# A hint on the branch back in the two loops of expert steps

### What does this kernel compute?

```python
# one layer, 2048 prompt rows and 32 rows of a running stream, D = 1024
m = hybrid_mixer(x)                       # x @ w_in, two convolution/recurrence branches, @ w_out
x = layer_norm(ALPHA * x + m)
# top-1 of 4 groups, then top-2 of its 4 experts; 16 experts of width 256
h = silu(x @ w1[e]) * (x @ w3[e]) * gate[e]
x = layer_norm(ALPHA * x + sum_e h @ w2[e])
```

### Which lines change?

Both loops in `steps` are opened by a new helper. It makes the same loop on the same engine, with a hint for the branch that closes the round: the first instruction of each round names that branch and where it leads. Bounds, bodies and waits stay.

```diff
-            with eng.Fori(3, PLAN // 2 - FTAIL) as h:
+            with repeat(eng, 3, PLAN // 2 - FTAIL) as h:
                 with eng.If(h < pairs - FTAIL):
                     emit(h * 2, 0, h, 2, None)
                     emit(h * 2 + 1, 1, h, 2, None)
...
-            with eng.Fori(0, (FPAIR - 2) // 2) as i:
+            with repeat(eng, 0, (FPAIR - 2) // 2) as i:
                 for at in range(2):
...
+        def repeat(eng, a, b):
+
+            return nc.Fori(a, b, engines=bass.OrderedEngineSet([eng.engine]), hint_back_edge=True)
```

### What does the profiler show before the change?

The page is one execution under the profiler, slowest core; times in us unless marked ns, Lnnn a source line. Parts: engine busy times, 40 slices in busy tenths (PEclk is TensorE's granted clock), DMA queues, the critical chain, the costliest instruction groups (busy, mean ns, idle before and its releaser), DMA issues. The chain is left out here.

```text
span 1253.6 us, 20946 instructions
## 1 busy us (share of the span) xinstructions
PE 1147.5 (92%) x5826; PEld 1028.3 (82%) x5827; DVE 791.7 (63%) x1511; ACT 539.1 (43%) x689; POOL 181.0 (14%) x189
## 2 busy tenths in 40 slices
PE   6999999999999999999999795699998999999980
PEld 6999999999999999788888674578886777787760
DVE  5666554644554467466666558466654889787775
ACT  4465343444353355122232122445552766656430
POOL 1000000000000001023222224060000222212322
PEclk9999999999999999999999996899998999999995
DMA  5332579568836525434542317756766689777654
GB/s 188 124 92 79 138 88 118 95 131 116 114 80 260 209 88 166 134 135 135 155 148 101 88 68 258 266 176 226 266 244 239 251 317 347 291 269 284 220 201 151
DMA packets 87132, 221.07 MB, mean 176 GB/s; under 512 B 19137, under 2 KB 45793, under 8 KB 80801
## 3 DMA queue, kind: packets, MB, share of 16 engines
q1 hardware_dynamic: 58544, 131.47, 31.1%
q0 software_dynamic: 18160, 59.53, 14.1%
q10 hardware_dynamic: 10368, 29.37, 12.0%
HBM read 134.80 MB, written 85.53 MB: 176 GB/s over the span
## 5 line engine op out<-in xcount | busy, mean ns | idle before, releaser
L1367 PE MATMUL ps_h<-w_hi,xt_hi 128*128 x336 | 136.3, 406 | 1.3 <-issue 1.3
L1367 PE MATMUL ps_h<-w_hi,xt_lo 128*128 x336 | 132.6, 395 | 0.0
L1367 PE MATMUL ps_h<-w_lo,xt_hi 128*128 x336 | 132.4, 394 | 0.0
L284 PE MATMUL ps_vb_c<-x_hi,w_hi 128*128 (+1 forms) x320 | 114.3, 357 | 10.3 <-DVE x_lo L453 10.3
L284 PE MATMUL ps_vb_c<-x_hi,w_lo 128*128 (+1 forms) x320 | 114.0, 356 | 0.0
L284 PE MATMUL ps_vb_c<-x_lo,w_hi 128*128 (+1 forms) x320 | 113.2, 354 | 0.0
L284 PE MATMUL ps_va_b<-x_hi,w_lo 128*128 (+1 forms) x320 | 112.7, 352 | 0.0
L284 PE MATMUL ps_va_b<-x_hi,w_hi 128*128 (+1 forms) x320 | 112.6, 352 | 0.0
L284 PE MATMUL ps_va_b<-x_lo,w_hi 128*128 (+1 forms) x320 | 111.8, 349 | 0.0
L1030 DVE TENSOR_TENSOR w_lo<-w_raw,w_hi 128x2048 f32 (+1 forms) x32 | 73.1, 2287 | 16.7 <-ACT w_hi L1025 16.3
L1367 PEld LDWEIGHTS ps_h<-w_hi,xt_hi 128*128 128x128 f32 x336 | 64.2, 191 | 13.6 <-issue 1.5
(11 more groups left out here) (333 smaller groups left out, 2653.3 us busy)
## 6 DMA issues: line engine op xcount, KB each, us to landing
w_raw<-in_w SPq DMA_DIRECT2D x48, 1024.0 KB, 7.6
w_lo_p<-xs_scr SPq DMA_DIRECT2D x43, 512.0 KB, 6.0
o_scr<-w_lo_p SPq DMA_DIRECT2D x42, 512.0 KB, 3.2
o_scr<-x_raw ACTq DMA_DIRECT2D x40, 512.0 KB, 7.5
w_raw<-in_w_in POOLq DMA_DIRECT2D x19, 512.0 KB, 3.6
x_raw<-in_x_t SPq DMA_DIRECT2D x20, 416.0 KB, 3.4
xs_scr<-x_raw ACTq DMA_DIRECT2D x16, 512.0 KB, 8.3
x_hi_p<-y_scr SPq DMA_DIRECT2D x16, 512.0 KB, 4.3
```

What stands on the lines that cost most here:

```text
L284: mm = pe.matmul(ps[i][:, 0:CHUNK], w[:, i, k], x[:, k, bass.ds(c * CHUNK, CHUNK)], start=(k == 0 and n == 0), stop=(k == KT - 1 and n == 2))
L1367: mm = pe.matmul(ps_h[par][:], x[:, par, k], w[:, bass.ds(at, 1), k].rearrange("p o n -> p (o n)"), start=(k == 0 and n == 0), stop=(k == ...
```

### How long did it take before?

| | before |
|---|---|
| median of 3 runs (lowest, highest) | 1257.2 us (1253.93, 1258.43) |
| profiled execution: time, span | 1255.3 us, 1253.6 us |
| mean granted TensorE clock | 0.965 |
| busy: TensorE matmuls, VectorE, ScalarE, GpSimd | 92%, 63%, 43%, 14% of the span |
| chain that ended last: TensorE, issue | 20%, 4% of the span |

### What did the forecast say?

TensorE was taken to bound the working rounds. Plus 0.8 us, minus 0 to 1.2 us, came to nothing beyond the earlier runs' 4.5 us spread: 1256.5 us predicted, range 1250 to 1262 us.

### Did it help?

The edit cost 0.78% of the run time.

The changed kernel takes 1262.68 us (median of 10 runs, 1261.23 to 1268.84); the kernel before took 1253.91 us beside it (10 runs, 1250.67 to 1258.43). The ratio is 1.0078 with a 95% interval of 1.0058 to 1.0097: slower by 0.6 to 1.0% (the quotient of the two medians is 1.0070). The profiled execution of the changed kernel took 1263.45 us, with a span of 1261.7 us and a mean granted TensorE clock of 0.964.

What follows compares the result with a forecast made beforehand.

Steps and rivals of the forecast that it cites:

- it can only act where an engine closes a round: Both loops of expert steps: the hint can change time only at round ends; every matmul, transfer and wait stays.
- Expected price of the empty rounds: First loop's 8 empty rounds: they keep their 0.7 us and the hint adds 0.1 us each, 0.8 us more.
- Expected gain at the branches back of the second loop: Second loop's three branches back: at most 0.4 us saved per edge, near 1.2 us for three, part of it swallowed.
- The way to a slower end: Hint costs 0.7 us in each of 8 empty rounds, 5.6 us, plus an added second-loop fetch: 1264 us.

### Why was the prediction wrong?

**The main cause.** While one of the two hinted loops of expert steps runs, the code behind that loop is not fetched. VectorE comes to that code and stands still, for 2.44 us in the fourth step behind the first loop and for 4.75 us in the third step behind the second. The whole change cost 0.78% (0.58 to 0.97). With VectorE alone hinted the kernel lost 0.60% (0.38 to 0.83), with both waits; with every engine but VectorE hinted it lost 0.04% (-0.11 to 0.19), with neither; with an empty instruction in place of each hint it lost 0.11% (-0.04 to 0.26), again with neither. With the first loop alone hinted only the first wait was there and the loss was 0.38%, with the second alone only the second wait and 0.47%.

**The step that failed: "it can only act where an engine closes a round".** The prediction's sum looked at the first loop's empty rounds (the eight of its 13 rounds whose body is skipped) and at the three branches back of the second loop, and put what lies behind the loops at nothing. The runs showed that the hint also moved when the code behind the loop is fetched. In the kernel before, 2 recorded packets of instructions came while the first loop ran (850 to 950 us) and 4 while the second did (1035 to 1175 us); in the changed kernel 0 and 0, with the same 60 over the whole span, and VectorE paid for it with 7.2 us of standing still. The Trainium skill, "Runtime: NRT & Kernel Launch", section "Instruction fetch mechanics", says that the sequencer fetches the next page while it runs the current one; the packets inside the loops of the kernel before agree with that, and their absence from the hinted loops shows that it did not happen there.

**Expected price of the empty rounds, 0.8 us: about right, and not the main cost.** TensorE's gap at the end of the first loop, in which the eight empty rounds run, went from 5.60 to 6.65 us, 0.13 us a round. The empty instruction in place of the hint gave 6.68 us. The kernel with hints on all engines but VectorE has a gap of 6.63 us and is 0.04% slower (-0.11 to 0.19, which is -1.4 to 2.4 us): the runs can't tell whether this 1 us reached the end.

**Expected gain at the branches back of the second loop, 0 to 1.2 us: a loss.** TensorE's idle time at the first and last of them went from 0.49 and 1.01 us to 1.19 and 1.19 us (0.87 and 1.16 us with the empty instruction). The loop as a whole, from TensorE's transposes in its first step (step 22) to those in the step behind it (step 38), took 161.95 us before and 164.73 us after (1012.92 to 1177.65). With hints on VectorE alone, and with the second loop alone hinted, it took 163.3 us; in the three runs without a hint on VectorE there (the first loop alone, all engines but VectorE, the empty instruction) 161.9 to 162.1 us. So VectorE's hint cost some 1.3 us inside this loop too, by one profile of each kernel. In the first loop the hint made VectorE stand longer at the head of every working round. Its idle time at the head of one round, before:

```profile
890.72 0.42 DVE L1465 TENSOR_TENSOR ht_lo<-ps_ht,ht_hi 128x256 fp32r<-128x256 f32 x1 [1.35 <-issue]
```

After:

```profile
889.88 0.43 DVE L1469 TENSOR_TENSOR ht_lo<-ps_ht,ht_hi 128x256 fp32r<-128x256 f32 x1 [1.77 <-issue]
```

With an empty instruction in place of the hint this was 1.42 us. That no branch back waited for a fetch fits the record: from 850 to 950 us and from 1035 to 1175 us, in the hinted loops, not one packet of instructions came, so the rounds ran on code that was already there, and there was nothing to bring nearer.

**The way to a slower end: near in size by luck.** The prediction gave 1264 us if a hint cost as much as a whole empty round and the shifted code added a fetch at the second loop; 1262.68 us was measured. But a hint cost 0.13 us an empty round and not 0.7, and the shift alone (the empty instruction in place of the hint) cost nothing that could be measured. Waits for code did come, behind both loops, and not because the code had moved.

**How 7.2 us of VectorE's waiting became 8.1 us of span.** The two profiled executions have spans of 1253.6 and 1261.7 us. The engines meet in semaphores, so the steps behind a wait move with VectorE. TensorE's distance from its transposes at 979 us to the next ones is 13.04 us (979.38 to 992.42) where it was 10.49 us (979.66 to 990.15): 2.55 us from the first wait. From TensorE's last transposes of rows to the end of the span it is 62.3 us (1199.38 to 1261.7) where it was 58.7 us (1194.91 to 1253.6): 3.6 us from the second. In that tail TensorE's clock takes part. After VectorE's late results TensorE had been idle for 2.77 and then 1.48 us, and the last twelve output matmuls ran at a granted clock of 0.50. The stretch of the last step's first matmuls, and that of these twelve, in the changed kernel (stretch, length, busy time and count by engine, granted clock, DMA):

```profile
1210.30:1216.00 5.70, 5.70 (x24) 4.39 (x24) 1.59 (x3) 0.02 (x1) 0.00 (x0) 1.00 0.56 189
1224.20:1229.70 5.50, 5.48 (x12) 3.84 (x12) 2.15 (x2) 0.00 (x0) 0.00 (x0) 0.50 0.62 246
```

The kernel before had its slow stretch ahead of them, in the last step's first matmuls, and ran the same twelve at full clock:

```profile
1206.40:1209.80 3.40, 3.34 (x8) 2.67 (x9) 2.59 (x4) 0.00 (x0) 0.00 (x0) 0.54 0.61 236
1218.70:1221.70 3.00, 2.99 (x12) 2.19 (x12) 2.14 (x2) 0.00 (x0) 0.00 (x0) 1.00 0.60 244
```

The clock's 0.50 is its level of 1.2 GHz. The twelve matmuls took 5.50 us at 0.50 and 3.00 us at 1.00. Against these 2.5 us the 24 matmuls of the last step took 7.36 us before and 5.70 us after, so by an estimate from these rows the clock adds 0.8 us of the 3.6. Of the remaining 2 us of span, 2.8 us were lost inside the second loop, as told above, and 0.9 us were gained in the other stretches.

**What stays open.** The packets carry no engine's name: that one late packet behind each loop is VectorE's is read from the two runs with VectorE alone and all but VectorE hinted, one profile of each. Why the second wait is longer than the first, and why the changed kernel lost 2.8 us inside the second loop where the hint on VectorE alone cost 1.3 us, no run took apart. How the hint holds back the code behind the loop (whether it takes the place of the next block, or the fetch of it is simply not begun until the loop is left) is not shown by any record here. No run tried a hinted loop whose own code does not stay in the engine, where the hint might pay.

### What carries over to other kernels?

A hint on a branch back is not only an extra instruction: here it moved the fetching of the code behind the loop to the time after the loop. VectorE stood still for 2.44 and 4.75 us because of it, while the late code of the other four engines cost nothing that shows. Before adding a hint, count the instruction packets inside the loop: in these loops, whose rounds ran without fetching their own code again, there was nothing to gain, and the packets that did arrive were those of the code behind. When a change that touches only control flow moves the time, look for idle time put down to issue in straight code further on, not only at the branch, and hint one engine at a time to see who pays.

### What did the runs show that was not expected?

The packets that carry instructions are in the DMA table, and their order tells more than their number: 26 and 34 in both kernels, but 0 in place of 2 from 850 to 950 us and 0 in place of 4 from 1035 to 1175 us, while the hinted loops ran. The waits came late, not at the loop's exit: both began some 30 us after VectorE's first instruction behind the loop (954.20 to 984.04 us, and 1180.00 to 1209.07 us). And an empty round of a loop, a skip and a branch back, went from 0.70 to 0.83 us on TensorE with one more instruction (5.60 and 6.65 us for eight), for the hint and for the empty instruction alike.
